# Dense fills of a two-layer-block kernel's recurrence: two pieces per half, a count per slot, turns and value products behind them

**Trace summary.** The page is one execution under the profiler, slowest core; times in us unless marked ns, Lnnn a source line. Parts: engine busy times, 40 slices in busy tenths (PEclk is TensorE's granted clock), DMA queues, the critical chain, the costliest instruction groups (busy, mean ns, idle before and its releaser), DMA issues. The chain is left out here.

```text
span 936.4 us, 21287 instructions
## 1 busy us (share of the span) xinstructions
PE 903.4 (96%) x8666; PEld 864.6 (92%) x8666; DVE 640.6 (68%) x937; ACT 464.5 (50%) x730; POOL 116.0 (12%) x134
## 2 busy tenths in 40 slices
PE   6999999999999999999999999999999989899988
PEld 6988999999999987899999999999999877799988
DVE  5985866666564775667666666675997667656775
ACT  6564444444444556545444444459625453444452
POOL 1002200000121000030000015640007000000000
PEclk9999999999999999999999999999999999999999
DMA  9542455554555431244555445563434433234441
GB/s 347 178 142 92 167 188 184 180 179 127 183 185 191 169 135 54 83 141 175 179 179 179 165 156 185 207 232 131 174 136 126 113 114 75 86 115 139 163 171 46
DMA packets 22979, 144.52 MB, mean 154 GB/s; under 512 B 2920, under 2 KB 3176, under 8 KB 9088
## 3 DMA queue, kind: packets, MB, share of 16 engines
q1 hardware_dynamic: 21600, 140.26, 43.4%
q0 software_dynamic: 1168, 3.23, 1.7%
q10 hardware_dynamic: 144, 0.06, 0.0%
HBM read 142.47 MB, written 1.06 MB: 153 GB/s over the span
## 5 line engine op out<-in xcount | busy, mean ns | idle before, releaser
L511 PE MATMUL ps<-XH,hi 128*128 128x256 f32 x1304 | 376.5, 289 | 7.9 <-DVE XL L2120 3.6
L512 PE MATMUL ps<-XL,hi 128*128 128x256 f32 x1304 | 371.7, 285 | 0.0
L513 PE MATMUL ps<-XH,lo 128*128 128x256 f32 x1304 | 371.5, 285 | 0.0
L511 PEld LDWEIGHTS ps<-XH,hi 128*128 128x128 f32 x1304 | 252.8, 194 | 13.6 <-issue 11.7
L1883 DVE TENSOR_TENSOR lo<-raw,hi 128x1024 fp32r<-128x1024 f32 (+1 forms) x212 | 245.2, 1198 | 23.6 <-ACT hi L1338 9.6
L512 PEld LDWEIGHTS ps<-XL,hi 128*128 128x128 f32 x1304 | 253.1, 194 | 0.1
L513 PEld LDWEIGHTS ps<-XH,lo 128*128 128x128 f32 x1304 | 252.9, 194 | 0.0
L511 PE MATMUL ps<-HH,hi 128*128 128x256 f32 x576 | 165.5, 287 | 9.9 <-DVE HL L1898 9.0
L512 PE MATMUL ps<-HL,hi 128*128 128x256 f32 x576 | 164.0, 285 | 0.0
L513 PE MATMUL ps<-HH,lo 128*128 128x256 f32 x576 | 164.0, 285 | 0.0
L1338 ACT ACTIVATE hi<-raw 128x1024 fp32r<-128x1024 f32 (+1 forms) x110 | 108.5, 986 | 34.7 <-DMA raw<-in_down 18.4
(11 more groups left out here) (376 smaller groups left out, 1183.1 us busy)
## 6 DMA issues: line engine op xcount, KB each, us to landing
raw<-in_wide SPq DMA_DIRECT2D x107, 1024.0 KB, 4.9
raw<-in_down SPq DMA_DIRECT2D x32, 704.0 KB, 4.0
BI<-bias_table POOLq DMA_DIRECT2D x16, 128.0 KB, 4.3
raw<-in_wide SPq DMA_DIRECT2D x2, 512.0 KB, 6.7
MEM<-in_mem SPq DMA_DIRECT2D x2, 512.0 KB, 6.9
X<-in_x SPq DMA_DIRECT2D x1, 1024.0 KB, 13.5
WG<-in_group SPq DMA_DIRECT2D x1, 768.0 KB, 16.6
out<-X SPq DMA_DIRECT2D x3, 256.0 KB, 2.4
```

What stands on the lines that cost most here:

```text
L511: nc.tensor.matmul(dst, wh, xh, start=first, stop=False, skip_group_check=True)
L512: nc.tensor.matmul(dst, wh, xl, start=False, stop=False, skip_group_check=True)
L513: return nc.tensor.matmul(dst, wl, xh, start=False, stop=last, skip_group_check=True)
```

**Starting point.**

| what | value |
|---|---|
| median of 3 runs | 933.74 us |
| lowest, highest | 933.69, 938.27 us |
| the profiled execution's own time | 938.31 us |
| its span in the trace | 936.4 us |
| TensorE matmul busy | 903.4 us, 96% |
| TensorE weight load busy | 864.6 us, 92% |
| VectorE busy | 640.6 us, 68% |
| ScalarE busy | 464.5 us, 50% |
| GpSimd busy | 116.0 us, 12% |

**Computes.**

```python
u = _rms_norm(h, g_pre[i]).astype(w_in.dtype)
cols = u @ w_in[i]
...
y_a = _moba_attention(qa, ka, va, rel_bias) * jax.nn.silu(za)
y_b, z_b = _rwkv7_time_mix(b_cols, ...)
y_b = y_b * jax.nn.silu(z_b)
merged = jax.nn.sigmoid(gate_a) * (y_a @ p_a[i]) + jax.nn.sigmoid(gate_b) * (y_b @ p_b[i])
y = merged.astype(w_out.dtype) @ w_out[i]
...
def step(state, inp):                       # inside _rwkv7_time_mix
    r_t, w_t, k_t, v_t, a_t, b_t = inp
    sa = jnp.einsum('bhvk,bhk->bhv', state, a_t)
    state = (state * w_t[:, :, None, :] + sa[..., None] * b_t[:, :, None, :]
             + v_t[..., None] * k_t[:, :, None, :])
    return state, jnp.einsum('bhvk,bhk->bhv', state, r_t)
```

**Change tried.** In the recurrence's part of the list, a fill of half a unit becomes two fills of a quarter, each over four of the eight blocks of the contraction, into the same bank. The table `FILLS` says how many quarters each of the 34 slots gets (60 in all, as before in work). A slot's `mturn` and `mpv` now come behind its quarters; `mlog`, `madd` and `mnorm` stay ahead of them. The waits for the bank and the weights, and the splits on ScalarE and VectorE, go with the first quarter of a half; the bank is emptied after the last quarter of the unit.

```diff
--- before.py
+++ after.py
@@ -409,17 +409,18 @@
             own[at + 2].append(("mturn", 2 * p))
             own[at + 3].append(("mturn", 2 * p + 1))
             own[at + 4].append(("mpv", p))
-        fills_ = [("fill", u, half) for u in range(U_QA + 1, U_PA) for half in range(2)]
+        fills_ = [("fill", u, half, part) for u in range(U_QA + 1, U_PA) for half in range(2) for part in range(2)]
 
         slots = first + then
-        NO_FILL = (12, 15, 18, 21, 24)
+        FILLS = (4, 2, 2, 2, 1, 1, 1, 1, 2, 2, 2, 2, 3, 2, 2, 3, 2,
+                 3, 2, 2, 1, 1, 1, 1, 1, 2, 1, 1, 1, 2, 2, 2, 2, 1)
         for n, slot in enumerate(slots):
             second += slot
-            second += own[n]
-            if n not in NO_FILL and fills_:
-                second.append(fills_.pop(0))
-            if n == 0:
-                second.append(fills_.pop(0))
+            second += [x for x in own[n] if x[0] not in ("mturn", "mpv")]
+            for _ in range(FILLS[n]):
+                if fills_:
+                    second.append(fills_.pop(0))
+            second += [x for x in own[n] if x[0] in ("mturn", "mpv")]
             if n == 2:
                 second += [("stats", 6, 0), ("h",)]
             if n in (27, 31):
@@ -876,23 +877,27 @@
             def unit_rw(u):
                 simple(XH, XL, 0, lambda u: from_x(32) if u == U_RW else None)(u)
 
-            def fill(u, half):
+            def fill(u, half, part=None):
 
                 g = first_group(u)
+                ks = range(KD) if part is None else range(part * KD // 2, (part + 1) * KD // 2)
+                first = not part
                 gate = U_GATE <= u < U_PA or U_QA <= u < U_VA or U_ZA <= u < U_GATE
                 if gate:
-                    if half == 0:
-                        bank_free(g)
-                    half_ready(u, half)
-                    for k in range(KD):
+                    if first:
+                        if half == 0:
+                            bank_free(g)
+                        half_ready(u, half)
+                    for k in ks:
                         c = slice((half * KD + k) * P, (half * KD + k + 1) * P)
                         last = product(PROJ[g % 2][:, half * T:(half + 1) * T], hi[:, u % 4, c], lo[:, u % 4, c],
                                        XH[:, k, :], XL[:, k, :], half == 0 and k == 0, k == KD - 1)
...
@@ -907,7 +912,7 @@
                     last = rows(u, g + half, 8 * half, 4, YAH, YAL)
                     if half == 0:
                         last.then_inc(part_done, 1)
-                if half == 1:
+                if half == 1 and part != 0:
                     last.then_inc(unit_done, 1)
 
             def rows(u, g, n0, nk, rh, rl):
@@ -1599,9 +1604,10 @@
                     nc.scalar.activation(hi[:, u % 4, half * h:(half + 1) * h], raw[:, u % 4, half * h:(half + 1) * h],
                                          ACT.Copy).then_inc(hi_ready, 1)
 
-            def fill(u, half):
-                split_half(u + AHEAD, half)
-                if half and U_ZA <= u < U_GATE:
+            def fill(u, half, part=None):
+                if not part:
+                    split_half(u + AHEAD, half)
+                if half and part != 0 and U_ZA <= u < U_GATE:
                     j = u - U_ZA
                     act.wait_ge(za_in, j + 1)
                     z = ZA[:, 2 * j:2 * j + 2, :]
@@ -2301,10 +2307,11 @@
                 parts[0] += 1
                 dve.wait_ge(part_done, parts[0])
 
-            def fill(u, half):
-                split_half(u + AHEAD, half)
+            def fill(u, half, part=None):
+                if not part:
+                    split_half(u + AHEAD, half)
                 g = first_group(u)
-                if u < U_PA and half == 0:
+                if u < U_PA and half == 0 or part == 0:
                     return
                 if u < U_KA:
                     take(u, QA[:, 2 * (u - U_QA):2 * (u - U_QA) + 2, :], SCALE)
```

More of the change, by code:

```diff
@@ L891, in fill @@
                 elif U_VA <= u < U_ZA:
[L892 to L895, removed]
+                    if first:
+                        if half == 0:
+                            bank_free(g)
+                        half_ready(u, 1)
+                    for k in ks:
                         xh, xl = (r[:, k, half * P:(half + 1) * P] for r in (XH, XL))
```

**Outcome.**

| | kernel before | changed kernel |
|---|---|---|
| median of 21 runs each | 936.37 us | 939.25 us |
| lowest, highest | 933.21, 938.75 us | 935.34, 942.12 us |
| profiled execution, its span | 938.31, 936.4 us | 939.55, 937.6 us |
| first Gram product to the dense products behind the recurrence (traces) | 176.82 us | 180.17 us |

The account below looks back on a forecast made before the run. TensorE was taken to set the time, losing short waits for VectorE and ScalarE; removed waits of 7.2 us less new waits of 1.5 us gave 5.7 us net, so 928.0 us, range 924.8 to 932.5 us.

Parts of the forecast that it names:

- The waits that were to go: In the recurrence: transposes 4.2 us, SAO 1.4, YM 1.0 and PR 0.6 go, 7.2 us in all; TOK and ST mostly stay.
- new waits of 1.5 us: Added in the recurrence by slots with one quarter and by the value products' later VectorE work; put at 1.5 us.
- Value products: In their slots, their VectorE work comes later; counted within the 1.5 us of new waits.
- Thinned slots: Slots 4 to 7, 20 to 24, 26 to 28: one quarter, 1.4 us, must hide VectorE's two or three operations per level.
- its way to the other side: Twelve thinned level slots each expose about a microsecond of VectorE's chain: 12 us against 7.2 us, 938.5 us; slower chance 0.06.
- Each covered: Attention's transposes, behind at least one quarter (1.4 us): each wait, longest 1.1 us, should be covered, 4.2 us in all.

**Why the prediction was wrong.**

The prediction was 928.0 us, 5.7 us below the 933.7 us of three runs; over 21 runs the kernel before took 936.37 us and the changed one 939.25 us, slower by 0.3%. That is outside the range of 924.8 to 932.5 us, and within 0.5% of the kernel before, which had been given a chance of 0.34. The main cause: the waits of TensorE in the recurrence were not removed but moved (11.2 us before, 11.7 us after), and its clock stood at half for longer (1.7 us lost before, 5.1 us after). Two parts of the change make the loss. With the value products alone put back ahead of the next pair's logits the kernel took 935.3 us; with that, and two quarters again in each of slots 4 to 7 (taken from slots 12 and 15), it took 933.0 us, 0.29% below the kernel before.

The times of the runs say the same as the traces. Among runs with a mean granted clock of 0.994 the changed kernel took 937.0 us (mean of 3) and the kernel before 936.8 us (13): at one clock the two are level, as their waits are. But the changed kernel's runs have a median clock of 0.992, and those of the kernel before 0.994 to 0.995; 0.002 to 0.003 of 937 us is 1.9 to 2.8 us, most of the 2.9 us between the medians.

- **The waits that were to go.** Right as far as it went: the 4.2 us of the transposes and the waits for SAO, YM in slot 19, and PR went, and so did the wait for ST, which was not expected to: 7.9 us in all.
- **The step that failed first: new waits of 1.5 us.** They were 8.5 us: YM (VectorE's result of a level of the inverse) 3.0, TOK (ScalarE's copy of transposed inputs) 1.7 more, PTS (its copy of transposed probabilities) 1.9 more, TensorE's own issue 1.2 more and WU (VectorE's result of the apply step) 0.7. The prediction had named two of the places they would come from, the thinned slots and the value products, and sized them without looking at what else stands in VectorE's queue at each slot; the bank that a later transpose holds it did not name.
- **Value products.** The prediction said that their VectorE work comes later in its slot, and that the wait for TOK mostly stays as it was. In slot 22 "later" means behind the whole softmax of the next pair, about 5 us on VectorE (796.79 to 801.9 us); ScalarE, held by that, copies TOK late, and TensorE's wait for it grew from 1.0 to 2.7 us. With the value products ahead again it was 1.4 us, and the fall of the clock behind it cost 1.7 us instead of 3.4.
- **Thinned slots.** The prediction feared them as its way to the other side, at about a microsecond in each of twelve, 938.5 us; that this is near the measured 939.25 us is luck, for only two waits for YM showed behind them, 1.84 us in slot 6 and 1.1 us in slot 21, and the second is mostly the transposes' (next point). The first comes from a token shift of four operations, 2.38 us, that the quarter of cover (1.4 us) no longer hid: with three of the four left out, that wait was gone. But the kernel was not faster (941.0 us): the attention's first bias rows then came too late by 2.89 us, and slot 11 waited 3.3 us. In that run an earlier first group won nothing: VectorE and the bias rows, not TensorE, set how early the attention could begin.
- **Transposes.** "Each covered" was true of their own waits only. A transpose at the end of its slot still holds a bank that a step of the next slot needs, so 1.9 us came back as waits for PTS, and about 1.3 us as a longer wait for YM in slot 21. With the value products ahead and two quarters in slots 4 to 7, the recurrence took 173.75 us with the transposes behind the quarters (YM in slot 21 1.7 us) and 174.84 us with them ahead (0.4 us): of 4.2 us, 1.1 us is won.
- **The clock: no term at all.** Fills were counted as cover only. At both long waits of the changed kernel TensorE's granted clock fell to 0.50, and the matmuls behind them ran slower: a set of 32 small ones in slot 6 took 1.93 us where it took 1.10 us before.

What stays open: whether a fall follows a given wait. A wait of 1.83 to 1.84 us in slot 6 was followed by a fall in two traces and by none in a third. The table of slots 4 to 7 put back alone shortened the recurrence by 2.9 us but moved the median by only 0.6 us (938.7 us); its trace lost time to the clock ahead of the recurrence as well, and why is not settled. It also took four quarters from slots 12 and 15, and what those are worth was not separated from it. The second group's thinned slots were never set back by themselves.

**What to carry to other kernels.**

Before moving a filler or a consumer, read the in-order queues of all engines at the slot it moves to: the cost of "later" is whatever stands ahead of it there, here a softmax of 5 us. A wait that is covered on one instruction can come back at the next user of the same bank, so count net waits of the whole stage, not of the lines that move. And give the clock a term: here a wait of 2.7 us among thin slots was followed by a fall that cost 3.4 us more.

**What the runs showed of the hardware.**

The granted clock stood in 2.5 us stretches at 1.00 or at 0.50, with values between only where a fall began or ended: 2.4 and 1.2 GHz. The Trainium skill, "TensorE: Matmul & The Clock Gate", section "What's actually happening", says that the clock has these two states and that recent activity decides; the traces agree on the states (1.00 and 0.50), and no run here isolates the activity.

In all eight traces (the two kernels and the six variants of the changed one) the clock fell behind the wait for TOK in slot 23. Where that wait was 1.0 to 1.4 us (five traces), the fall cost 1.7 us; where it was 2.7 us (three), 3.4 us.

The spread of the runs goes with the clock. Of the changed kernel's 21 runs the fastest took 935.34 us at a mean granted clock of 0.996 and the two slowest 942.1 us at 0.989: 0.007 of 937 us is 6.6 us, and the spread is 6.8 us. At one mean granted clock the kernels differ much as their waits do (the clock is given to 0.001, which is worth 0.9 us). At 0.994 the kernel before took 936.8 us (13 runs, waits 11.2 us in its trace), the changed one 937.0 us (3; 11.7), with the value products ahead 935.0 us (6; 9.6), with slots 4 to 7 alone set back 935.6 us (2; 10.1), with both 933.0 us (3; 8.1), and with both and the transposes ahead too 934.4 us (2; 9.4). So differences of 3 us between single profiled executions say little, and the span of the stage in question, with its own waits and clock, says more.
